# Attention plan of an encoder layer: when a head group's projections are issued, and where its key copies stand in the copy queue

**Profiler page.** The page is one execution under the profiler, slowest core; times in us unless marked ns, Lnnn a source line. Parts: engine busy times, 40 slices in busy tenths (PEclk is TensorE's granted clock), DMA queues, the critical chain, the costliest instruction groups (busy, mean ns, idle before and its releaser), DMA issues.

```text
span 1172.5 us, 20220 instructions; the slowest of 8 cores (1164.9 to 1172.5 us)
## 1 busy us (share of the span) xinstructions
PE 1074.1 (92%) x6695; PEld 588.0 (50%) x6800; DVE 511.5 (44%) x685; ACT 416.1 (35%) x818; POOL 324.2 (28%) x709
## 2 busy tenths in 40 slices
PE   3979789689888868999999999999999999999997
PEld 2847365347565468544444444444444444444443
DVE  4755756766627731134334777521212121132222
ACT  5513145145343338822222788611111111121111
POOL 6625367566727665300100000011111000000000
PEclk9989989889989989999999999999999999999999
DMA  9653533334323540561500553264444320133331
GB/s 241 158 108 69 99 64 77 73 68 92 72 46 77 114 91 3 76 123 19 90 1 31 198 186 126 55 108 73 72 73 83 62 36 1 73 108 108 111 119 58
DMA packets 49446, 100.92 MB, mean 86 GB/s; under 512 B 7968, under 2 KB 20384, under 8 KB 49216
## 3 DMA queue, kind: packets, MB, share of 16 engines
q0 software_dynamic: 18768, 36.31, 19.4%
q1 hardware_dynamic: 30576, 63.30, 18.0%
HBM read 100.24 MB, written 16.78 MB: 100 GB/s over the span
## 4 chain that ended last, share of the span: by engine, by line
PE 67%; DMA 8%; DVE 7%; issue 6%; ACT 5%; SPq 3%; POOL 2%; DVEq 0%; ACTq 0%; POOLq 0%
PE ps L708 38%; PE ps L947 13%; DMA arena<-arena 6%; PE ps L770 6%; DMA arena<-x 2%; PE ps L898 2%; PE ps L892 2%; DVE arena L1214 2%; ACT arena L1093 2%; POOL arena L1407 2%; PE ps L782 2%; SPq L1505 2%; PE ps L837 2%; DVE arena L1203 1%; DVE arena L1196 1%
## 5 line engine op out<-in xcount | busy, mean ns | idle before, releaser
L708 PE MATMUL ps<-arena 128*128 128x512 bf16 x2865 | 663.1, 383 | 8.8 <-DVE arena L1203 3.7
L708 PEld LDWEIGHTS ps<-arena 128*128 128x128 bf16 x2944 | 286.6, 99 | 330.2 <-issue 16.7
L1407 POOL TENSOR_SCALAR_AFFINE_SELECT arena<-arena 128x128 bf16<-128x128 bf16 (+2 forms) x576 | 225.9, 425 | 152.0 <-ACT arena L1024 151.3
L1024 ACT ACTIVATE arena<-ps 128x448 bf16<-128x448 f32 (+1 forms) x160 | 91.1, 570 | 209.2 <-PE ps L837 207.9
L947 PE MATMUL ps<-arena 128*128 128x512 bf16 x690 | 151.4, 379 | 0.7
L1311 DVE TENSOR_TENSOR arena<-ps,arena 128x512 bf16<-128x512 f32 x76 | 52.6, 692 | 207.5 <-PE ps L708 206.8
L1214 DVE TENSOR_TENSOR arena<-arena 128x512 bf16<-128x512 f32 x96 | 99.7, 1047 | 66.1 <-DMA arena<-arena 65.6
L1143 ACT ACTIVATE arena<-ps 128x512 f32<-128x512 f32 x76 | 45.4, 597 | 213.0 <-PE ps L708 212.9
L1355 POOL DMA_DIRECT2D arena<-w_fg x22 | 12.2, 554 | 369.5 <-PE ps L708 369.5
L947 PEld LDWEIGHTS ps<-arena 128*128 128x128 bf16 x704 | 68.9, 98 | 83.1
L1196 DVE TENSOR_TENSOR arena<-ps,arena 128x512 bf16<-128x512 f32 x96 | 65.9, 687 | 76.1 <-PE ps L708 75.5
(11 more groups left out here) (85 smaller groups left out, 772.8 us busy)
## 6 DMA issues: line engine op xcount, KB each, us to landing
arena<-x SPq DMA_DIRECT2D x32, 512.0 KB, 5.8
y<-arena SPq DMA_DIRECT2D x31, 512.0 KB, 2.9
arena<-arena SPq DMA_DIRECT2D x192, 64.0 KB, 2.0
arena<-y SPq DMA_DIRECT2D x16, 512.0 KB, 4.2
arena<-w_qk POOLq DMA_DIRECT2D x24, 256.0 KB, 5.4
arena<-arena SPq DMA_DIRECT2D x48, 128.0 KB, 3.2
arena<-w_fg POOLq DMA_DIRECT2D x22, 256.0 KB, 4.2
arena<-w_fu POOLq DMA_DIRECT2D x22, 256.0 KB, 4.9
```

The lines of the kernel that those rows point to most:

```text
L708: m = e.matmul(where(key), lhsT=lhs, rhs=rhs, start=(c == 0), stop=(c == 7))
L1024: e.activation(out=PT[i % 6][:, 0:w], in_=where(("S", i))[:, 0:w], func=AF.Exp, scale=0.125).then_inc(taken(("S", i))[0], 1)
L1407: m = e.affine_select(out=v, in_=v, pattern=pattern, compare_op=ALU.is_ge, fill=nought, base=base, channel_multiplier=slope)
```

**Starting point.**

| what | value |
|---|---|
| TensorE (PE) busy over the span | 1074.1 us, 92% |
| VectorE, ScalarE, GpSimd busy | 44%, 35%, 28% |
| PE busy in 60 to 90 us, granted clock | 21.77 us of 30, 0.84 |
| PE busy in 120 to 150 us, granted clock | 23.18 us of 30, 0.92 |
| PE busy in 210 to 240 us, granted clock | 23.47 us of 30, 0.84 |
| PE busy in 420 to 450 us, granted clock | 21.09 us of 30, 0.83 |
| one `sin` (L1196), `cos` (L1203), `add` (L1214) on VectorE | 687, 680, 1047 ns |

**Computes.**

```python
h = rms_norm(x, norm_mix_pre[l])
proj = h @ w_in[l]
u_pool, q, k, v, g_pool, g_attn = jnp.split(proj, split_pts, axis=-1)
...
q = apply_rope(q, cos, sin)      # xf * cos + rot * sin, rot swaps the halves of a head
k = apply_rope(k, cos, sin)
for gi, (window, dil) in enumerate(((128, 1), (512, 4), (2048, 16))):
    o, lse = dilated_window_attention(q[:, :, hs], k[:, :, hs], v[:, :, hs], dil, radius)
...
mix = (sigmoid(g_pool) * y_pool + sigmoid(g_attn) * y_attn) @ w_out[l]
x = x + rms_norm(mix, norm_mix_post[l])
f = (silu(h2 @ w_ffn_gate[l]) * (h2 @ w_ffn_up[l])) @ w_ffn_down[l]
x = x + rms_norm(f, norm_ffn_post[l])
```

**Change tried.** Four edits, all in the plan. The four key copies of a unit stand in the copy queue behind the swap of its last query block instead of its second. The plan's estimates of a swap, of an `add` and of the key copies are changed. Before a unit's first scores the plan issues further projection steps until its clock reaches the unit's estimated readiness. Units 1 to 11 are due three groups sooner (unit 2 thereby ahead of value slab 2, unit 8 ahead of slab 4), and 24 units of steps instead of 15 are issued ahead of the first scores.

```diff
-        if m == 0 and tb == 1:
+        if m == 0 and tb == 3:
             self.sp.append(("keys", u))
         ...
-        at = self.charge("dve", 0.69) + 3.0 / 0.2155
+        at = self.charge("dve", 0.69) + 4.2 / 0.2155
         self.free_at[k] = self.charge("dve", 0.69)
         def add():
             ...
-            done = self.charge("dve", 0.8, at) + (4.6 / 0.2155 if m == 1 else 0.0)
+            done = self.charge("dve", 1.0, at)
+            if m == 0 and tb == 3:
+                done = max(done, at + 5.0 / 0.2155)
             self.unit_done[u] = max(self.unit_done.get(u, 0.0), done)
...
                 self.flush_tag(("add", n))
+        while self.unit_done.get(u, 0.0) > self.now() and self.run(1.0, lambda: self.pick(i)):
+            pass
         self.stall(self.unit_done.get(u, 0.0))
...
-        add(0, 5, 8.0, *unit(1))
+        add(0, 2, 8.0, *unit(1))
+        add(0, 10, 8.0, *unit(2))
         add(0, 12, 8.0, *slab(2))
-        add(0, 13, 8.0, *unit(2))
         for u in range(3, 12):
             jp, g = UNITS[u]
-            add(max((jp - 1) * 40 + (-1, 28, 36)[g], 0), jp * 40 + 8 * g - 3, 8.0, *unit(u))
+            add(max((jp - 1) * 40 + (-1, 28, 36)[g], 0), jp * 40 + 8 * g - 6, 8.0, *unit(u))
...
-        self.run(15.0, lambda: self.pick(0))
+        self.run(24.0, lambda: self.pick(0))
         self.scores(0)
```

**After the run.** The edit saved 2.3% of the run time.

The changed kernel takes 1149.14 us (median of four runs, 1148.69 to 1151.46) against 1176.85 us before: ratio 0.9772, 95% interval 0.9753 to 0.9791, 27.7 us less by the medians. The profiled execution took 1148.69 us, its span on the slowest core is 1147.2 us. Now and then a run shows a lower granted clock on the cores of one die and takes longer (1202.71 us once before, 1296.45 us once in an experiment); such runs are not in the ratios.

The account below looks back on a forecast made before the run. The prediction took TensorE to set the time through attention, losing 31 us in waits before scores and about 8 us in slow matmuls after them. Of these 39 us it took half, 20 us, for 1157 us, range 1139 to 1178.

Parts of the forecast that it names:

- Main source: TensorE in attention: 24.6 us in four waits on the rotation's add plus 6.5 us on the cosine product, 31 us together.
- 8 us of slow matmuls: TensorE after the four waits: slowed matmuls cost about 8 us, estimated from one pair (5.58 against 3.18 us).
- Earlier projections as the remedy: TensorE before a unit's first scores: projection work moved into the waits, no arithmetic added; about 39 us could be won.
- Three groups of lead for each unit: Between a unit's projections and its scores: three groups more lead, some 10 us at 3.4 us a group.
- Key copies: Copy queue: key copies ahead of the last two swaps held up adds that VectorE waited 65.6 us for.
- the swap of 4.38 us: Copy queue: one swap on the chain took 4.38 us, used to time when the key copies land.
- copies behind the last swap: Copy queue: key copies issued there should land about when the last add ends, inside the new lead.
- Bank waits from back-to-back units: Units 1 and 2: a block costs VectorE 2.4 us against TensorE's 1.8 us, so part of the wait returns.
- its worst case: Swap buffers choke, key copies delay adds: 31 us of waits stay, some 10 us bank waits added, 1187 us; slower: 0.07.
- Filler missing near 420 to 450 us: TensorE late in attention: some filler is also missing where it is already starved; no size given.
- Half of 39 us: Whole kernel: half of the 39 us that could be won was taken, 20 us, giving 1157 us.

**Why the forecast of 1157 us was near, and its reason wrong.**

The main cause of the 27.7 us: the four copies of a unit's keys no longer stand in the copy queue in front of two query swaps, and adds stand later in VectorE's list. Both together, that is the key copies' place and the three estimates with no projection issued earlier (below: the copy-queue side), took the kernel from 1177.71 to 1153.78 us (23.9 us); the key copies' place alone took it from 1175.97 to 1160.86 us (15.1 us), with every engine's own order as before, and the plan's estimate of a swap alone (4.2 us for 3.0, which sets adds later) gave 8.5 us. With the key copies' place alone VectorE's waits on swaps fell from 65.6 to 38.4 us.

*Main source.* The forecast took the 31 us of TensorE's waits before scores (24.6 us before four first scores, 6.5 us on the cosine product), and 8 us of slow matmuls behind them, as what could be won. That step failed. With the copy-queue side alone these waits still came to 31.9 us (27.0 and 4.9) while almost the whole gain was there; and with the filling alone taken out of the change (15 units ahead of the first scores again, and no steps run until a unit is ready), 18.5 us of waits before scores returned and the time stayed, 1149.94 us against 1149.14.

*Earlier projections as the remedy.* They help less than forecast. The earlier due groups, the 24 units and the filling, without the copy-queue side, gave 10.9 us. On top of the copy-queue side they give at most a few us (ratio 0.9786 to 0.9772, the intervals overlap). Why so little can be read from TensorE's waits in the kernel with the copy-queue side alone and in the changed one, 60 to 500 us: 27.0 us of waits before first scores are gone, but waits on the cosine product rose from 4.9 to 12.6 us (9.5 before scores, 3.1 before projections) and waits of value matmuls on masks from 10.5 to 18.5 us (8.0 + 7.4 + 3.1), so 15.7 us of the 27.0 came back. That TensorE then runs into the pace of VectorE and GpSimd is the reading of these rows; it was not isolated.

*Three groups of lead for each unit.* The forecast gave each unit some 10 us more between its last block and its first scores. This was read from the due numbers and is not what the plan does. It already issued most units early; 25.2, 17.2 and 12.7 us of work lie ahead of the last three units both before and after. The four that waited got 7 to 25 us more, the second and fourth 9.5 and 6.0 us more, the others nearly nothing or less. Nor do 3.4 us a group hold beyond the first groups: over the 160 groups the mean was 2.5 us. Also, the second of the waits (6.3 us at 146 us) was that of the third unit, not of the second.

*Key copies.* The forecast saw that copies ahead of a swap hold up the adds, and named VectorE's 65.6 us, but put no term of its sum on it. It is the largest single edit: 15.1 us alone, and about 5 us on top of everything else (1154.96 us with the copies put back in the changed kernel). The sign stood in its own row: the swap of 4.38 us at 78.47 us, which it took for a swap's usual time, went out right behind four key copies, where the median copy of a swap lands in 2.0 us. The copy queue before (start, us, number of DMAs; L1505 are key copies, L1495 swaps):

```profile
74.03 3.76 SPq L1505 DMA_DIRECT2D arena<-arena  x4
77.94 23.21 SPq L1495 DMA_DIRECT2D arena<-arena  x16
```

Its remark that copies behind the last swap would land about when the last add ends was nearly right: with the copy-queue side alone they came last in two of the four waits before first scores.

*Bank waits from back-to-back units.* The forecast expected projections to wait for banks, and as its worst case 10 us of new bank waits on top of first-score waits that stay. TensorE's waits on the cosine product, which empties a bank, were 10.2 us (6.5 + 3.7) before and 12.6 us after, little more. Without the copy-queue side, the earlier projections did bring what was feared, 21.0 us (17.2 + 3.8) with 14.6 us of first-score waits on the add left; the time was still 10.9 us shorter.

*Filler missing near 420 to 450 us.* The forecast counted this starved stretch as a loss that stays. Groups 120 to 136, at 391 to 438 us, took 46.8 us before, 39.0 us after, and 38.8 us with the copy-queue side alone, where no projection is issued earlier; so that loss did not come from missing filler in the main.

*Half of 39 us.* 20 us was taken, 27.7 us came. The nearness is luck and not a confirmation, because the sum was made of another term; the forecast also gave a time within 2% the better chance, 0.55 against 0.38 for what came.

Left open: how the plan's longer estimate of a swap gives its 8.5 us. It places 70 of 96 adds, instead of 46, behind the products of two further blocks, but VectorE's waits on swaps fell only from 65.6 to 59.0 us. The rows point to the output products, which have fewer adds ahead of them in VectorE's list: waits of value matmuls on them fell from 10.6 to 1.1 us, while the waits before first scores rose from 24.6 to 29.1 us. No run isolates this. Nor is the part of the clock separated from that of the waits: the profiled core's mean granted clock went from 0.972 to 0.987.

**What to carry to other kernels.**

On an engine that works its list in order, ask of every row of waits what stands behind it: a wait in a side engine costs most where it holds steps that would empty a bank for the engine that sets the time. Look at the copy queue in the same way: put short transfers that something waits for ahead of bulk copies that are needed later, and give a planner the landing time that the trace shows. The sum of waits on the busiest engine is not what their removal returns; run one with the waits left in before booking them.

**What the runs showed of the hardware.**

Issuing was not free on the queue: one key copy of 128 KB took 0.59 us to issue and one copy of a swap, 64 KB, 0.58 us, against 3.2 and 2.0 us from issue to landing (medians of the kernel before). The Trainium skill, "DMA: Bandwidth & Descriptors", section "Issuing engines are not separate DMA queues", calls the time to initiate a DMA "usually small relative to the DMA itself"; for one copy the rows give 18% and 29%. But four key copies in a row occupied the queue for 2.4 to 3.9 us in each unit, longer than the landing of a swap's copy, and the swap right behind them then took 4.7 to 8.1 us to land, where the median swap took 2.6 us.

A core's granted clock fell where TensorE had stood: behind the 8.1 us wait 14 matmuls took 5.58 us at 0.57 of full speed, near the lower of the two levels, 1.2 and 2.4 GHz, and the same 14 took 3.18 us at 1.00 right after. The Trainium skill, "Perfetto Trace Analysis", section "Matmul Optimizations", says that the matmul engine scales its power with its utilization and asks for matmuls back to back; the trace agrees, 0.57 against 1.00. Yet waits of 27.0 us with their slow stretches could stay in a kernel that was 23.9 us faster, so such a stretch alone is no measure of what its removal is worth.
